# Turning rows between the parts of a weight chunk, and finishing w_out 2's rows chunk by chunk

**Profile.** One profiled execution on the slowest core, in us unless ns is written; L12 is line 12 of the kernel. 1 busy time (PEld: TensorE's weight loads), 2 busy tenths in 40 slices (PEclk: granted clock), 3 DMA queues, 4 the chain that ended last, 5 costly groups with the idle time before them and its releaser, 6 DMA issues.

```text
span 2476.5 us, 41603 instructions
## 1 busy us (share of the span) xinstructions
PE 2337.7 (94%) x16266; PEld 2169.9 (88%) x16266; DVE 1523.0 (61%) x1703; ACT 1073.7 (43%) x1235; POOL 123.0 (5%) x246
## 2 busy tenths in 40 slices
PE   3999989799999999999899999997999999999997
PEld 3899668799998899988699995796999988999976
DVE  7988688645554476644645994445655644566545
ACT  5463253544443344433544436345444433344433
POOL 0000013000001100001200000000000011000010
PEclk9999999999999999999999997798999999999999
DMA  9988749555555588745464550153555555555552
GB/s 397 421 325 334 314 179 369 168 186 186 186 186 193 181 290 284 272 166 193 124 204 153 187 178 25 69 186 103 181 175 186 184 180 195 187 174 181 187 186 103
DMA packets 162949, 506.35 MB, mean 204 GB/s; under 512 B 8110, under 2 KB 12494, under 8 KB 134046
## 3 DMA queue, kind: packets, MB, share of 16 engines
q1 hardware_dynamic: 161536, 500.28, 57.5%
q0 software_dynamic: 752, 3.47, 0.5%
q10 hardware_dynamic: 576, 1.44, 0.2%
HBM read 503.06 MB, written 2.10 MB: 204 GB/s over the span
## 4 chain that ended last, share of the span: by engine, by line
PE 83%; DMA 6%; DVE 6%; ACT 3%; issue 1%; SPq 0%; ACTq 0%; DVEq 0%
PE pb L547 19%; PE pb L534 18%; PE pb L536 18%; PE pb L535 18%; DMA raw<-w_in 3%; DMA raw<-w_out 2%; DMA raw<-w_ada 1%; PE pb L513 1%; PE pb L515 1%; PE pb L514 1%; DVE wlo L430 1%; PE pb L664 1%; ACT whi L423 1%; DVE x L1545 1%; DVE raw L441 1%
## 5 line engine op out<-in xcount | busy, mean ns | idle before, releaser
L430 DVE TENSOR_TENSOR wlo<-raw,whi 128x1024 fp32r<-128x1024 f32 (+1 forms) x712 | 861.7, 1221 | 770.5 <-ACT whi L423 770.1
L423 ACT ACTIVATE whi<-raw 128x1024 fp32r<-128x1024 f32 (+1 forms) x712 | 744.1, 1054 | 1077.6 <-PE pb L536 712.5
L534 PE MATMUL pb<-xh,whi 128*128 128x256 f32 (+2 forms) x3760 | 1066.6, 284 | 5.5 <-DVE xl L1736 2.5
L535 PE MATMUL pb<-xl,whi 128*128 128x256 f32 (+2 forms) x3760 | 1066.5, 284 | 0.0
L536 PE MATMUL pb<-xh,wlo 128*128 128x256 f32 (+2 forms) x3760 | 1065.8, 283 | 0.0
L534 PEld LDWEIGHTS pb<-xh,whi 128*128 128x128 f32 x3760 | 712.7, 190 | 6.8 <-DVE wlo L430 3.0
L535 PEld LDWEIGHTS pb<-xl,whi 128*128 128x128 f32 x3760 | 713.9, 190 | 0.0
L536 PEld LDWEIGHTS pb<-xh,wlo 128*128 128x128 f32 x3760 | 712.5, 190 | 0.0
L547 PE MATMUL pb<-whi,stg 128*128 128x512 f32 x1664 | 450.4, 392 | 17.2 <-DVE wlo L430 5.7
L547 PEld LDWEIGHTS pb<-whi,stg 128*128 128x128 f32 x1664 | 313.6, 189 | 86.2 <-issue 9.1
L547 PE MATMUL pb<-wlo,stg 128*128 128x512 f32 x832 | 257.9, 391 | 0.0
(11 more groups left out here) (352 smaller groups left out, 1678.1 us busy)
## 6 DMA issues: line engine op xcount, KB each, us to landing
raw<-w_ada SPq DMA_DIRECT2D x79, 1024.0 KB, 7.3
raw<-w_ffn_gate SPq DMA_DIRECT2D x44, 1024.0 KB, 5.2
raw<-w_ffn_up SPq DMA_DIRECT2D x44, 1024.0 KB, 5.2
raw<-w_ffn_down SPq DMA_DIRECT2D x44, 1024.0 KB, 4.8
raw<-w_gate SPq DMA_DIRECT2D x44, 1024.0 KB, 5.1
raw<-w_up SPq DMA_DIRECT2D x44, 1024.0 KB, 5.1
raw<-w_down SPq DMA_DIRECT2D x44, 1024.0 KB, 4.8
raw<-w_in SPq DMA_DIRECT2D x40, 1024.0 KB, 5.1
```

The lines of the kernel that those rows point to most:

```text
L423: act.activation(to, src, ACT.Copy).then_inc(hi_ready, 1)
L430: dve.tensor_tensor(to, src, hi, ALU.subtract).then_inc(raw_done, 1)
L534: mm(o, whi[:, s, t], xh[:, k, c0:c1], start=(k == 0), stop=False)
L535: mm(o, whi[:, s, t], xl[:, k, c0:c1], start=False, stop=False)
```

**Timings so far.**

| | before |
|---|---|
| median of three runs | 2478.99 us (2477.65 to 2479.47) |
| profiled execution, its own time | 2478.26 us |
| its span | 2476.5 us |
| TensorE busy in the span | 2337.7 us (94%) |
| VectorE, ScalarE busy | 1523.0 us (61%), 1073.7 us (43%) |
| mean granted TensorE clock | 0.969 |

**Computes.**

```python
def rms_norm(x, w, eps=1e-6):
    return x * lax.rsqrt(mean(x * x, -1) + eps) * w

# block 1
h = rms_norm(x, g_pre_mix) * (1 + scale_m) + shift_m
o = concatenate([mla_mixer(h @ w_in), gla_mixer(h @ w_in)]) @ w_out
x = x + gate_m * rms_norm(o, g_post_mix)
h = rms_norm(x, g_pre_ffn) * (1 + scale_f) + shift_f
f = (silu(h @ w_ffn_gate) * (h @ w_ffn_up)) @ w_ffn_down
x = x + gate_f * rms_norm(f, g_post_ffn)
# block 2
h = concatenate([meta_tokens_2, x])
y = concatenate([fox, diff, conv] of rms_norm(h, g_pre_mix_2) @ w_in_2)
h = h + rms_norm(y @ w_out_2, g_post_mix_2)
u = rms_norm(h, g_pre_ffn_2)
h = h + rms_norm((silu(causal_dwconv(u @ w_gate_2)) * (u @ w_up_2)) @ w_down_2, g_post_ffn_2)
return h[16:]
```

**Patch.** Half of the turned tiles (k from 8 to 15) are no longer turned ahead of the next product: TensorE turns four of them behind the second eighth of its first chunk and four behind the fourth (`pe_turn_more`), with their own PSUM banks. The first FFN iteration is taken out of its loop for that on TensorE, and on ScalarE and VectorE, where the splits of halves 4 to 7 now stand between the turned tiles. Behind w_out 1 the two row tiles are finished one after the other instead of step by step.

In w_out 2 the rows of chunk c-1 are turned behind the fourth eighth of chunk c; ScalarE squares them and VectorE scales them by the gain for 512 features at a time, into partial sums. The two meta tokens stay with features on partitions: they are scaled, added and squared there in 128x32 pieces, and a matmul with a matrix of ones sums over partitions. Their tokens and gain come as one more small input, `meta_columns`. GpSimd's work on them is dropped.

```diff
                     mm(o, whi[:, s, t], xl[:, k, c0:c1], start=False, stop=False)
                     last = mm(o, wlo[:, s, t], xh[:, k, c0:c1], start=False, stop=(k == KT - 1))
             last.then_inc(used, 1)
-            if behind is not None and h == behind[0]:
-                behind[1]()
+            if behind is not None and h in behind:
+                behind[h]()
     def products(w, s, t, hh, first=False):
...
         dve_row_scale(n, t, r)
         dve.tensor_scalar(to, src, rstd[0:r, n, t:t + 1], None, ALU.mult).then_inc(sem("normed"), 1)
+    def turn_bank(n, k):
+        if n == 0:
+            return k % 8
+        return 4 + k if k < 4 else k - 4 if k < 8 else 4 + k % 4
+    def turn_rows_of(n):
+        rows = pre_rows(n)
+        return [rows[1], rows[0], rows[2]] if n == 2 else rows
+    def turn(n, k, row, last):
+        r, c, _, src = row
+        p = pt(pb[:, turn_bank(n, k), c:c + r], src[:, k * P:(k + 1) * P], kc[0:r, K_ID:K_ID + r])
+        if last:
+            p.then_inc(sem("turned"), 1)
     def pe_turn_rows(n):
-        rows = pre_rows(n)
-        rows = rows[1:] + rows[:1] if n == 3 else rows
-        order = [(k, j) for j in range(len(rows)) for k in range(8)]
-        order += [(k, j) for k in range(8, KT) for j in range(len(rows))]
-        for k, j in order:
-            if k == 0:
-                pe.wait_ge(sem("normed"), NORMED_AT[n] + j + 1)
-            if k > 7 and j == 0:
-                pe.wait_ge(sem("turned_out"), KT * n + k - 7)
-            r, c, _, src = rows[j]
-            turn = pt(pb[:, k % 8, c:c + r], src[:, k * P:(k + 1) * P], kc[0:r, K_ID:K_ID + r])
-            if j == len(rows) - 1:
-                turn.then_inc(sem("turned"), 1)
-        pe.wait_ge(sem("turned_out"), KT * n + (12 if n else KT))
-    def act_turned(n, width, scale=None, shift=None):
+        rows = turn_rows_of(n)
+        for j, row in enumerate(rows):
+            pe.wait_ge(sem("normed"), NORMED_AT[n] + j + 1)
+            for k in range(8):
+                turn(n, k, row, j == len(rows) - 1)
+        if n == 0:
+            for k in range(8, KT):
+                pe.wait_ge(sem("turned_out"), k - 7)
+                for j, row in enumerate(rows):
+                    turn(n, k, row, j == len(rows) - 1)
+            pe.wait_ge(sem("turned_out"), KT)
+        else:
+            pe.wait_ge(sem("turned_out"), KT * n + 8)
+    def pe_turn_more(n):
+        def four(k0, ready):
+            pe.wait_ge(sem("turned_out"), KT * n + ready)
+            rows = turn_rows_of(n)
+            for k in range(k0, k0 + 4):
+                for j, row in enumerate(rows):
+                    turn(n, k, row, j == len(rows) - 1)
+        return {1: lambda: four(8, 4), 3: lambda: four(12, 12)}
+    def act_turned(n, width, scale=None, shift=None, lo=0, between=lambda h: None):
         for k in range(KT):
+            for h in {8: (4,), 12: (5, 6, 7)}.get(k, ()):
+                between(h)
             act.wait_ge(sem("turned"), KT * n + k + 1)
             sc = 1.0 if scale is None else scale(k)
             bi = 0.0 if shift is None else shift(k)
-            act.activation(xf[:, k, 0:width], pb[:, k % 8, 0:width], ACT.Identity, scale=sc, bias=bi)\
+            act.activation(xf[:, k, lo:width], pb[:, turn_bank(n, k), lo:width], ACT.Identity, scale=sc, bias=bi)\
                .then_inc(sem("turned_out"), 1)
     def dve_split_x(width, ready, before, first=lambda hs: None):
-        for j in range(4):
-            if j < 2:
-                first((2 * j, 2 * j + 1))
+        for j, hs in enumerate(((0, 1), (2, 3), (4,), (5, 6, 7))):
+            first(hs)
             dve.wait_ge(ready, before + 4 * j + 4)
             ks = slice(4 * j, 4 * j + 4)
             dve_link(dve.tensor_copy(xh[:, ks, 0:width], xf[:, ks, 0:width]))
...
                               ALU.subtract).then_inc(sem("x_split"), 1)
     def act_pairs(u, w, a0, a1, mid, end, then, at=in_row, at_last=in_row, nu=8,
-                  in_last=None, mid_at=12):
+                  in_last=None, mid_at=12, split=4):
...
             nxt()
             end(i)
+        if split > 4:
+            body(a0, at, lambda: halves(16, 20, a0, at), lo=split)
+            a0 += 1
         with act.Fori(a0, a1 - 1) as i:
             body(i, at, lambda: halves(16, 20, i, at))
         body(a1 - 1, at_last, then, in_last)
-    def dve_pairs(u, w, a0, a1, mid, end, then, ada=None):
+    def dve_pairs(u, w, a0, a1, mid, end, then, ada=None, split=4):
         def halves(lo, hi, i, at):
...
                 pe.wait_ge(*gated(n))
                 ada_rows(gateF, 0)
                 pe.wait_ge(sem("gate_out"), 1)
+            elif g == 0:
+                pair(0, behind=pe_turn_more(2 * b + 1))
+                with pe.Fori(1, n) as i:
+                    pair(i)
             else:
                 with pe.Fori(0, n) as i:
                     pair(i)
...
         pool.dma_start(gateF[:, :], row("g_post_mix_2", 0, D).to_broadcast([P, D])).then_inc(sem("g2_in"), 16)
-        pool.dma_start(xm[0:2, :], a["meta_tokens_2"][Q0:META, :]).then_inc(sem("g2_in"), 16)
-        pool.wait_ge(sem("g2_in"), 32)
-        pool.wait_ge(sem("om_out"), 1)
-        pool.tensor_tensor(xms[0:2, :], om[:, :], gateF[0:2, :], ALU.mult).then_inc(sem("o_gained"), 1)
-        pool.wait_ge(sem("o_gained"), 1)
-        pool.wait_ge(sem("o_taken"), POST_AT[6] + NT)
+        pool.dma_start(meta_in, a["meta_columns"]).then_inc(sem("g2_in"), 16)
+        pool.wait_ge(sem("o_taken"), POST_AT[7])
         pool.dma_start(gateF[:, :], row("g_post_ffn_2", 0, D).to_broadcast([P, D])).then_inc(sem("g3_in"), 16)
         ffn(1, W_FFN2)
...
             chunk(U_WIN2 + 4, W_WIN2 + 8, 0, 0, T2, i=i, nu=8)
         pe_mixer2()
+        def turn_o(c):
+            pe.wait_ge(sem("oT_out"), c + 1)
+            for t in range(NT):
+                for k in range(4 * c, 4 * c + 4):
+                    last = pt(pb[:, 4 * (c % 2) + t, (k % 4) * P:(k % 4 + 1) * P], oT[:, k, 2 + t * P:2 + (t + 1) * P], ident)
+                last.then_inc(sem("o_tr"), 1)
+        def rows_read(n):
+            pe.wait_ge(sem("o_taken"), POST_AT[6] + NT * n)
+            pe.wait_ge(sem("o_sq"), NT * n)
+        def meta_sum(n, ready):
+            pe.wait_ge(sem("meta_step"), ready)
+            mm(pb[:, 2, 2 * KT * n:2 * KT * (n + 1)], ones, heads_free[:, 0:2 * KT], start=True, stop=True)\
+                .then_inc(sem("meta_ss"), 1)
         pe.wait_ge(sem("o2_out"), HEADS2)
         for c in range(4):
             at_least(pe, sem("oT_out"), c - 1)
-            chunk(U_WOUT2 + 4 * c, W_WOUT2 + 8 * c, 4 * (c % 2), 0, NQ, behind=None if c else (FH // 2 - 1, pe_turn_yd))
-        for k in range(KT):
-            if k % 4 == 0:
-                pe.wait_ge(sem("oT_out"), max(3, k // 4 + 1))
-            last = pt(pb[0:2, k // 4, (k % 4) * P:(k % 4 + 1) * P], oT[:, k, 0:2], ident)
-        last.then_inc(sem("om_tr"), 1)
-        for t in (1, 0):
-            if t == 0:
-                pe.wait_ge(sem("om_out"), 1)
-            for k in range(KT):
-                last = pt(pb[:, 4 * t + k // 4, (k % 4) * P:(k % 4 + 1) * P], oT[:, k, 2 + t * P:2 + (t + 1) * P], ident)
-            last.then_inc(sem("o_tr"), 1)
-        pe.wait_ge(sem("o_taken"), POST_AT[6] + NT)
-        pe.wait_ge(sem("rms"), RMS_AT[6] + 3)
+            if c >= 2:
+                rows_read(c - 1)
+            chunk(U_WOUT2 + 4 * c, W_WOUT2 + 8 * c, 4 * (c % 2), 0, NQ,
+                  behind={FH // 2 - 1: pe_turn_yd} if c == 0 else {3: lambda: turn_o(c - 1)})
+        turn_o(3)
+        meta_sum(0, 2)
+        meta_sum(1, 4)
+        pe.wait_ge(sem("meta_step"), 5)
+        rows_read(4)
         pe_turn_rows(3)
         pe_ffn(1, U_FFN2, W_FFN2, 2 * KT + 2 * 4 * sum(GROUPS))
...
                 split_hi(U_WOUT + 2 * (h // 2), W_WOUT + h, h % 2, i, 8, 8)
         for h in range(4, 8):
             split_hi(U_WOUT + 2 * (h // 2), W_WOUT + h, h % 2, 3, 8, 8)
-        act_row_stats(4, [(0, pb[:, 0:4, :])], lambda t: (sem("o_taken"), POST_AT[4] + 1))
-        first_hi(U_FFN, W_FFN, hs=(0, 1))
-        act_row_stats(4, [(1, pb[:, 4:8, :])], lambda t: (sem("o_taken"), POST_AT[4] + 2))
+        act.activation(stat[:, 4, 3:4], stat[:, 4, 3:4], ACT.Sqrt, bias=eps)
+        act_row_stats(4, [(t, pb[:, 4 * t:4 * t + 4, :]) for t in range(NT)],
+                      lambda t: ((used, W_FFN) if t else (sem("o_taken"), POST_AT[4] + 1)))
+        act_norm_stats(1, lambda t: (sem("post4"), t + 1), lambda: first_hi(U_FFN, W_FFN, hs=(0, 1)))
         first_hi(U_FFN, W_FFN, hs=(2, 3))
-        act_norm_stats(1, lambda t: (sem("post4"), t + 1))
         act.wait_ge(raw_done, 2 * U_FFN)
-        act_turned(1, SEQ, lambda k: mods[:, 3, k:k + 1], lambda k: mods[:, 2, k:k + 1])
+        act_turned(1, SEQ, lambda k: mods[:, 3, k:k + 1], lambda k: mods[:, 2, k:k + 1],
+                   between=lambda h: first_hi(U_FFN, W_FFN, hs=(h,)))
         def after_ffn():
```

(150 more changed lines are left out.)

**Estimate beforehand.** The prediction took TensorE to bound the kernel, with gains only at the handovers: net 6 us ahead of FFN 2, 1 us ahead of FFN 1 and nothing ahead of w_in 2, giving 2472 us, between 2467 and 2478.

**Outcome.** Run time stayed within half a per cent, down by 0.14%.

| | before | changed |
|---|---|---|
| median | 2479.06 us (20 runs) | 2475.13 us (20 runs) |
| ratio | | 0.9986, 95% interval 0.9981 to 0.9992 |
| span of the profiled execution | 2476.5 us | 2473.0 us |

The kernel is 3.9 us faster, by 0.14%. First the page of the changed kernel: busy time by engine, then the granted clock in 40 slices.

What follows compares the result with a forecast made beforehand.

Steps and rivals of the forecast that it cites:

- The three terms of the forecast: Net gains claimed: 6 us ahead of FFN 2 (w_out 2's added turns counted), 1 us ahead of FFN 1, nothing ahead of w_in 2.
- TensorE bounds the kernel, and only the handovers count.: Whole kernel: TensorE busy 94% of the span; gains read at norm-and-turn handovers, less anything put between back-to-back matmuls.
- Ahead of FFN 2: a handover of 17 us instead of 28.: From w_out 2's last product (given as 1678.4) to FFN 2's first matmul (1706.4): 28 us becomes 17, 11 us off.
- the terms given for it: Ahead of FFN 2, off: meta turning 2.5 us, squarings and gain 4.5, residual 2.36 against about 1, late turns 5.32; ScalarE copies added.
- the 4.5 us estimated: Ahead of FFN 2: estimated saving from three quarters of two full-row squarings and of one gain product leaving the path.
- Back come 40 turns at 0.12 us, 5 us, net 6 us.: 24 turns inside w_out 2 and 16 in FFN 2's first chunk, 0.12 us each at full clock, cost 5 us; net gain 6.
- Ahead of FFN 1: four copies and the new order of the row tiles for 2.9 us, against 16 turns for 2 us: net 1 us.: Ahead of FFN 1: four copies fewer save 1.7 us, row-tile order about 1.2; 16 turns in the chunk cost 2; net 1.
- Ahead of w_in 2: 3 us sooner, 24 turns for 3 us, nothing.: Ahead of w_in 2, where 40 turns took 7.54 us: product starts some 3 us sooner, 24 turns cost 3 us; no gain.
- The strongest way to the other side: first chunks at half clock and waits in their middle, 3 us at each of three places, 2482 us.: First chunks start at half clock and wait for late tiles, losing 3 us at three places, more in w_out 2: 2482 us.

**Why the kernel ended inside the forecast range, and where the sum failed.**

The forecast was 2472 us, between 2467 and 2478; measured were 2475.13 us, 3.9 us of gain instead of 7. The forecast gave a chance of 0.66 to a gain of over 0.2%; the measured 0.14% lies in the band that it gave 0.29. Late turning stands below for turning tiles 8 to 15 inside the next product's first chunk instead of ahead of it.

The main cause of the measured 3.9 us: they are the difference of two larger things. Finishing w_out 2's rows chunk by chunk and keeping the two meta tokens on partitions makes the kernel much faster: with all late turning taken out of the changed kernel, and the rest kept, it took 2466.09 us, 12.4 us less than before. In its profile FFN 2's stage is 12.34 us shorter and w_out 2's 1.78 us longer, and the new order of the two row tiles behind w_out 1 gives 1.57 us. No run separates the rows' part from the meta tokens'. The late turning takes most of the 12.4 us away: set alone into the kernel before, ahead of FFN 1 and w_in 2 only, it cost 8.5 us (2486.55 against 2478.04 us), and in the changed kernel it makes the stages at FFN 1, w_in 2 and FFN 2 longer by 1.34, 4.86 and 2.15 us.

That the time fell into the range is in part luck. The three terms of the forecast were 6, 1 and 0 us; in the profiles they were 8.4 us at w_out 2 and FFN 2, 0.2 us at FFN 1 and a loss of 5.2 us at w_in 2, so 2.4 us missed to the good side make up for part of 6.0 us missed to the bad one. The four other stages differ by some 1.6 us each, two up and two down, and cancel.

- *TensorE bounds the kernel, and only the handovers count.* This held in the main. Ahead of FFN 2 the first product starts 11.77 us sooner, and 10.19 us of it are left at the first down product, with 16 turns (1.75 us) between; w_in 2's turns were paid in full. But the rest of each FFN is 1.6 us longer too (see below).
- *Ahead of FFN 2: a handover of 17 us instead of 28.* The forecast counted from 1678.4 us, which is the turn of the meta rows and not the last product of w_out 2. From the turn behind the last copy to `oT` to the first product the kernel before took 27.96 us, the changed one 16.09 us (28.94 and 17.17 us with the copy). The size is near right, but the terms given for it lead to about 18 us even before VectorE's split. What brought it down are two terms that were sized too dear: the squarings and gain products left more than the 4.5 us estimated (5.4 us from the end of the meta rows' copy, or of the last turn, to the residual), and only four of the eight tiles that ScalarE takes out stand in the chain (1.58 us).
- *Back come 40 turns at 0.12 us, 5 us, net 6 us.* The 24 turns in w_out 2 took 2.62 us and the 16 in FFN 2's first chunk 1.75 us, 0.109 us each at full clock (8 in 0.87 us), and the net gain was 8.4 us (-10.19 and +1.77): better than forecast. The changed kernel began FFN 2 at a low clock (0.57 in the first 4 us), but this was no new cost, since the kernel before did so too (granted 0.50 from 1704 to 1708 us).
- *Ahead of FFN 1: four copies and the new order of the row tiles for 2.9 us, against 16 turns for 2 us: net 1 us.* It was 0.23 us. The product starts 3.5 us sooner, 1.57 us of it by the new order and 1.96 us by the late turning, and the 16 turns take 1.75 us: both were sized well enough. The missing term was the clock: with late turning the first 4 us of the product were granted 0.61, without it 1.00, and the 1.5 us that are left go there.
- *Ahead of w_in 2: 3 us sooner, 24 turns for 3 us, nothing.* This is the step that failed. The product started 1.4 us sooner, not 3, because once the turns are gone the start hangs on ScalarE's copies of four tiles (1.63 us) and VectorE's split (2.04 us), which this term left out. The 24 turns took 4.24 us, since the 16-row meta tiles stand between tiles of 128 rows; with the turns ordered by row group they took 2.74 us. The price could be read before: 40 such turns in 7.54 us are 0.19 us each, not 0.12. And the first 4 us ran at half clock, 1.9 us. Together these make 4.7 of the 5.2 us where none was forecast, and with w_in 2's turning put back alone 4.24 us of it returned.
- *The strongest way to the other side: first chunks at half clock and waits in their middle, 3 us at each of three places, 2482 us.* Half of this mechanism was there. All three first chunks began at a low clock in the changed kernel, at 1.5 to 1.9 us each and not 3; at FFN 2 that was no change from before. TensorE didn't wait for the late tiles. At FFN 1 and w_in 2 the turns at the handover, which looked like a cost, also have TensorE's clock back up before the product; moved into the product, they cost their whole length, and the product starts at the low clock besides.

Two terms stay open. TensorE waits 3.0 us inside FFN 1 and 2.1 us inside FFN 2, and behind this wait the clock fell to half in some profiles and not in others, at 1.6 us a time; the kernel before shows it at neither place, the changed kernel at both, and that accounts for the +1.60 and +1.58 us of the rests of FFN 1 and FFN 2. In FFN 1 it came in every other kernel profiled, the one without any late turning among them. In FFN 2 it came in all four kernels with late turning ahead of FFN 2 and in none of the three without. With one profile of each that is a hint of a link and no more; no run tried it.

**What to carry to other kernels.**

Work on the bounding engine in the idle time ahead of a product is nearly free, and at two of three places here it brought the clock back before the product: before moving it into the product, compare what the earlier start can save (here 1.2 to 2.0 us, as the next link of the chain took over) with its full length plus a start at half clock. The same move pays where the work leaves a chain of other engines' steps: the row work of w_out 2, spread over the chunks beside a product that left the other engines half idle, and the meta tokens kept on partitions took 10.6 us off the handover (28.94 to 18.32 us, with all late turning out) for 1.8 us more in w_out 2. Where small and full tiles must be turned together, group them by shape.

**What the hardware showed beyond that.**

A turn of 16 rows between turns of 128 rows costs more than a full one: 12 mixed turns took 2.12 us, grouped by shape 1.37 us, which is 0.125 us for each change of shape, and at full clock 8 turns of 128 rows take 0.87 us. Turns alone can bring the clock up: in the kernel with late turning out, 40 turns ran from 1217.1 to about 1225 us between FFN 1 and w_in 2, and the granted clock went from 0.50 to 0.91 and 1.00 within them:

```profile
1216.00:1220.00 4.00, 3.70 (x22) 0.50 0.00 0
1220.00:1224.00 4.00, 4.00 (x23) 0.91 0.58 179
1224.00:1228.00 4.00, 4.00 (x31) 1.00 0.69 219
```

They don't always keep it there. Ahead of FFN 2 in the kernel before, the turns ran from 1697.05 us up to the product at 1706.32 us. The clock rose near 1700 us and fell again near 1703.6 us, in the middle of the turns and with TensorE busy all the time, and the product began at half clock. In these lines the busy times are those of TensorE, its weight loads, VectorE, ScalarE and GpSimd, and the granted clock follows them:

```profile
1700.00:1704.00 4.00, 3.87 (x28) 2.54 (x27) 1.82 (x2) 3.46 (x10) 0.00 (x0) 0.91 0.00 0
1704.00:1708.00 4.00, 4.00 (x17) 2.96 (x18) 3.93 (x6) 3.71 (x8) 0.00 (x0) 0.50 0.00 0
```
